# Three rotating PSUM banks for transposed probabilities and one bank for the values

### What does this kernel compute?

```python
def attend(q, k, v, scale):
    s = jnp.einsum('bqhd,bkhd->bhqk', q, k).astype(jnp.float32) * scale
    p = jax.nn.softmax(s, axis=-1).astype(v.dtype)
    return jnp.einsum('bhqk,bkhd->bqhd', p, v)
...
        s_loc = jnp.einsum('bwhd,brwkhd->bhwrk', qr, kn).astype(jnp.float32) * NA_SCALE
        s_loc = (s_loc + bias.astype(jnp.float32)).reshape(B, H, GRID_W, kr * kc)
        s_ctx = jnp.einsum('bwhd,bchd->bhwc', qr, k_ctx).astype(jnp.float32) * NA_SCALE
        p = jax.nn.softmax(jnp.concatenate([s_loc, s_ctx], axis=-1), axis=-1).astype(v.dtype)
```

### Which lines change?

The transposed probabilities of a chunk come in pieces (latent keys, context keys), numbered through; piece number n goes to place n mod 3, the places being both banks of `pmid` and the second bank of `psum2`. A transposition waits for the `pt_lo` of three pieces before, and the two chains of semaphores for latent and context pieces become one. The values of a pair are multiplied in one piece at every second step, one step later than the first half of before, always into the first bank of `psum2`, and wait until the pair before has been scaled (`a_out`). ScalarE's copy of a finished pair stands behind the exponential of the step, and VectorE's addition and scaling behind the `pt_lo` of the step. `attention_scores` holds the matmuls for the scores, unchanged.

```diff
+        def turn_no(l, c):
+
+            return ATT_C0[l] + c + latent_parts(l, c)
+
+        TURN_PLACES = [pmid[:, 0:512], pmid[:, 512:1024], psum2[:, 512:1024]]
+
+        def turned_at(number, a, b):
+
+            return TURN_PLACES[number % 3][:, 0:b - a].rearrange("p (k q) -> p k q", q=P)
...
+        def turn_part(eng, l, c, m):
+
+            keys = chunk_info(l, c)[4]
+            a, b = keys[m]
+            number = turn_no(l, c) + m
+            eng.wait_ge(a_exp, ATT_C0[l] + c + 1)
+            wait_if(eng, a_ptl, number - 2)
+            for k in range(a // P, b // P):
+                last = eng.transpose(turned_at(number, a, b)[:, k - a // P, :], prob[:, c % 3, k * P:(k + 1) * P], ident[:, :])
+            last.then_inc(a_t, 1)
+
+        def weigh_values(eng, l, b):
+
+            c0 = ATT_C0[l]
+            kind, i, j, q0, keys = chunk_info(l, 2 * b)
+            tiles = [[k for k in range(TOK // P) if k >= SEQ // P or 0 <= k - near(kind, x)[0] < near(kind, x)[1]]
+                     for x in (q0, q0 + P)]
+            kc = sorted(set(tiles[0] + tiles[1]), key=lambda k: (k >= SEQ // P, not all(k in t for t in tiles), k))
+            wait_if(eng, a_out, c0 // 2 + b)
+            eng.wait_ge(a_rsum, c0 + 2 * b + 2)
+            for h in range(2):
+                eng.transpose(psum2[:, (2 + h) * P:(3 + h) * P], stat[:, (2 * b + h) % STATS, 2:3].broadcast_to([P, P]),
+                              ident[:, :])
+            eng.wait_ge(a_ptl, turn_no(l, 2 * b + 2))
+            vals = v_both[:, :, 2 * i + j, :] if kind == "mla" else vn_both[i][:, :, j, :]
+            both = psum2[:, 0:2 * P].rearrange("p (c q) -> p c q", c=2)
+            for k in kc:
+                c1, c2 = [h for h in range(2) if k in tiles[h]][0], [h for h in range(2) if k in tiles[h]][-1] + 1
+                dst, slots = both[:, c1:c2, :], slice(2 * (b % 2) + c1, 2 * (b % 2) + c2)
+                ph, pl = pt_hi[:, k, slots, :], pt_lo[:, k, slots, :]
+                first, end = k == kc[0], k == kc[-1]
+                if first:
+                    eng.matmul(dst, vals[:, k, :], ph, start=True, stop=False)
+                last = eng.matmul(dst[0:V_DIM], vals[:, k, 0:V_DIM], pl, start=False, stop=False)
+                if not first:
+                    last = eng.matmul(dst, vals[:, k, :], ph, start=False, stop=end)
+            last.then_inc(a_pv, 1)
...
+                parts = len(chunk_info(l, s - 2)[4]) if 2 <= s < n + 2 else 0
                 if s < n:
...
-                if 2 <= s < n + 2:
-                    c = s - 2
-                    keys = chunk_info(l, c)[4]
-                    eng.wait_ge(a_exp, c0 + c + 1)
-                    for a, b in keys:
-                        part = a // SEQ
-                        if part == 0:
-                            wait_if(eng, a_latent_lo, latent_parts(l, c))
-                        else:
-                            wait_if(eng, a_ptl, c0 + c)
-                        for k in range(a // P, b // P):
-                            last = eng.transpose(pmid[:, k * P:(k + 1) * P], prob[:, c % 3, k * P:(k + 1) * P], ident[:, :])
-                        last.then_inc((a_latent_t, a_t)[part], 1)
-                if s >= 4:
-                    b, part = (s - 4) // 2, s % 2
-                    kind, i, j, q0, keys = chunk_info(l, 2 * b)
-                    tiles = [[k for k in range(TOK // P) if k >= SEQ // P or 0 <= k - near(kind, x)[0] < near(kind, x)[1]]
-                             for x in (q0, q0 + P)]
-                    kc = sorted(set(tiles[0] + tiles[1]), key=lambda k: (k >= SEQ // P, not all(k in t for t in tiles), k))
-                    if part == 0:
-                        eng.wait_ge(a_ptl, c0 + 2 * b + 2)
-                        wait_if(eng, a_out, c0 // 2 + b - 1)
-                        eng.wait_ge(a_rsum, c0 + 2 * b + 2)
-                        for h in range(2):
-                            at = (b % 2) * 512 + (2 + h) * P
-                            eng.transpose(psum2[:, at:at + P], stat[:, (2 * b + h) % STATS, 2:3].broadcast_to([P, P]),
-                                          ident[:, :])
-                    vals = v_both[:, :, 2 * i + j, :] if kind == "mla" else vn_both[i][:, :, j, :]
-                    both = psum2[:, (b % 2) * 512:(b % 2) * 512 + 2 * P].rearrange("p (c q) -> p c q", c=2)
-                    for k in kc[:len(kc) // 2] if part == 0 else kc[len(kc) // 2:]:
-                        c1, c2 = [h for h in range(2) if k in tiles[h]][0], [h for h in range(2) if k in tiles[h]][-1] + 1
-                        dst, slots = both[:, c1:c2, :], slice(2 * (b % 2) + c1, 2 * (b % 2) + c2)
-                        ph, pl = pt_hi[:, k, slots, :], pt_lo[:, k, slots, :]
-                        first, end = k == kc[0], k == kc[-1]
-                        if first:
-                            eng.matmul(dst, vals[:, k, :], ph, start=True, stop=False)
-                        last = eng.matmul(dst[0:V_DIM], vals[:, k, 0:V_DIM], pl, start=False, stop=False)
-                        if not first:
-                            last = eng.matmul(dst, vals[:, k, :], ph, start=False, stop=end)
-                    if part:
-                        last.then_inc(a_pv, 1)
...
+                    attention_scores(eng, l, s)
+                for m in range(parts):
+                    turn_part(eng, l, s - 2, m)
+                if s >= 5 and s % 2:
+                    weigh_values(eng, l, (s - 5) // 2)
...
@@ -2156,28 +2171,25 @@
                     if c >= 4:
                         eng.wait_ge(a_pv, c0 // 2 + (c - 4) // 2 + 1)
                     kind, _, _, q0, keys = chunk_info(l, c)
-                    for a, b in keys:
+                    for number, (a, b) in enumerate(keys, turn_no(l, c)):
                         d = moved(kind, q0, a)
-                        if a < SEQ:
-                            eng.wait_ge(a_latent_t, latent_parts(l, c) + 1)
-                        else:
-                            eng.wait_ge(a_t, c0 + c + 1)
-                        eng.activation(pt_hi[:, (a + d) // P:(b + d) // P, c % 4, :],
-                                       pmid[:, a:b].rearrange("p (k q) -> p k q", q=P),
-                                       ACT.Copy).then_inc(a_latent_hi if a < SEQ else a_pth, 1)
-                if s >= 5 and s % 2 and s < n + 4:
-                    b = (s - 5) // 2
-                    kind, i, j, q0, _ = chunk_info(l, 2 * b)
-                    r, other, bank = slice(j * 64, j * 64 + 64), slice(64 - j * 64, 128 - j * 64), (b % 2) * 512
-                    eng.wait_ge(a_pv, c0 // 2 + b + 1)
-                    eng.activation(y_f[r, i if kind == "mla" else 4 + i, q0:q0 + 2 * P], psum2[other, bank:bank + 2 * P],
-                                   ACT.Copy).then_inc(a_copied, 1)
+                        eng.wait_ge(a_t, number + 1)
+                        eng.activation(pt_hi[:, (a + d) // P:(b + d) // P, c % 4, :], turned_at(number, a, b),
+                                       ACT.Copy).then_inc(a_pth, 1)
                 if s < n:
                     kind, i, j, q0, keys = chunk_info(l, s)
                     a, b = keys[0][0], TOK
                     eng.wait_ge(a_max, c0 + s + 1)
-                    wait_if(eng, a_t, c0 + s - 2)
+                    if s >= 3:
+                        eng.wait_ge(a_t, turn_no(l, s - 2))
                     eng.activation(prob[:, s % 3, a:b], pair[s % 2][:, a:b], ACT.Exp, bias=stat[:, s % STATS, 0:1], accum_out=stat[:, s % STATS, 1:2]).then_inc(a_exp, 1)
+                if s >= 5 and s % 2 and s < n + 4:
+                    b = (s - 5) // 2
+                    kind, i, j, q0, _ = chunk_info(l, 2 * b)
+                    r, other = slice(j * 64, j * 64 + 64), slice(64 - j * 64, 128 - j * 64)
+                    eng.wait_ge(a_pv, c0 // 2 + b + 1)
+                    eng.activation(y_f[r, i if kind == "mla" else 4 + i, q0:q0 + 2 * P], psum2[other, 0:2 * P],
+                                   ACT.Copy).then_inc(a_copied, 1)
...
@@ -2220,6 +2232,15 @@
                     eng.tensor_tensor(h_lo[:, k, 0:w], y_src(k, w), h_hi[:, k, 0:w].bitcast(F32), ALU.subtract)\
                        .then_inc(y_lo_done, 1)
 
+        def turned_lo(eng, l, c, m):
+
+            kind, _, _, q0, keys = chunk_info(l, c)
+            a, b = keys[m]
+            number, d = turn_no(l, c) + m, moved(kind, q0, a)
+            eng.wait_ge(a_pth, number + 1)
+            eng.tensor_tensor(pt_lo[:, (a + d) // P:(b + d) // P, c % 4, :], turned_at(number, a, b),
+                              pt_hi[:, (a + d) // P:(b + d) // P, c % 4, :].bitcast(F32), ALU.subtract).then_inc(a_ptl, 1)
+
         def attention_dve(eng, l):
 
             c0, n = ATT_C0[l], n_chunks(l)
@@ -2233,28 +2254,17 @@
                     a, b = chunk_info(l, s)[4][0][0], TOK
                     eng.wait_ge(a_s, c0 + s + 1)
```

(62 more changed lines are left out.)

### Where does the old version spend its time?

One profiled execution on the slowest core, in us unless ns is written; L12 is line 12 of the kernel. 1 busy time (PEld: TensorE's weight loads), 2 busy tenths in 40 slices (PEclk: granted clock), 3 DMA queues, 4 the chain that ended last, 5 costly groups with the idle time before them and its releaser, 6 DMA issues.

```text
span 2887.6 us, 42480 instructions
## 1 busy us (share of the span) xinstructions
PE 2807.2 (97%) x16327; PEld 2646.7 (92%) x16327; DVE 1482.7 (51%) x2293; ACT 947.4 (33%) x1526; POOL 263.3 (9%) x279
## 2 busy tenths in 40 slices
PE   7999999999988899999999999999999998999999
PEld 5999999989977789999999999999998987888887
DVE  6554355455477665533553555245346587633332
ACT  3221122233388642211222322112224388532231
POOL 1000000031234210000000100000003234000000
PEclk9999999999999999999999999999999999999999
DMA  6433243223100224322442234133223201233333
GB/s 224 135 122 99 82 137 122 82 63 78 32 14 12 79 74 134 124 85 81 137 133 58 88 117 134 55 123 117 72 65 87 58 14 46 81 95 107 90 100 90
DMA packets 361092, 262.99 MB, mean 91 GB/s; under 512 B 11086, under 2 KB 339188, under 8 KB 359952
## 3 DMA queue, kind: packets, MB, share of 16 engines
q1 hardware_dynamic: 359440, 256.86, 29.5%
q10 hardware_dynamic: 896, 4.46, 0.4%
q0 software_dynamic: 640, 0.09, 0.0%
HBM read 255.08 MB, written 2.10 MB: 89 GB/s over the span
## 4 chain that ended last, share of the span: by engine, by line
PE 89%; ACT 4%; DVE 3%; issue 2%; POOL 1%; DMA 0%; SPq 0%; POOLq 0%; ACTq 0%; DVEq 0%
PE pair L427 24%; PE pair L428 24%; PE pair L435 24%; PE pair L1311 2%; PE pair L1313 2%; PE pair L1312 2%; PE pair L682 2%; PE pmid L2109 2%; PE pair L683 2%; PE pair L684 2%; ACT prob L2180 1%; ACT pt_hi L2165 1%; DVE pt_lo L2254 1%; PE psum L2134 1%; PE psum L2136 1%
## 5 line engine op out<-in xcount | busy, mean ns | idle before, releaser
L427 PE MATMUL pair<-h_lo,w_hi 128*128 128x384 f32 (+1 forms) x2656 | 906.4, 343 | 0.7 <-ACT sg L1102 0.4
L428 PE MATMUL pair<-h_hi,w_hi 128*128 128x384 f32 (+1 forms) x2656 | 905.4, 343 | 0.0
L427 PEld LDWEIGHTS pair<-h_lo,w_hi 128*128 128x128 f32 x2656 | 498.5, 188 | 22.8 <-issue 0.6
L428 PEld LDWEIGHTS pair<-h_hi,w_hi 128*128 128x128 f32 x2656 | 498.8, 188 | 21.3
L403 DVE TENSOR_TENSOR w_lo<-w_raw,w_hi 128x1024 fp32r<-128x1024 f32 (+1 forms) x262 | 349.0, 1332 | 324.5 <-ACT w_hi L396 321.3
L435 PE MATMUL pair<-h_hi,w_lo 128*128 128x384 f32 (+1 forms) x2656 | 513.8, 343 | 0.0
L435 PEld LDWEIGHTS pair<-h_hi,w_lo 128*128 128x128 f32 x2656 | 463.4, 188 | 20.6
L396 ACT ACTIVATE w_hi<-w_raw 128x1024 fp32r<-128x1024 f32 (+1 forms) x262 | 296.2, 1131 | 539.8 <-PE pair L435 507.4
L427 PE MATMUL pair<-s_lo,w_hi 128*128 128x384 f32 (+1 forms) x1100 | 377.7, 343 | 0.0
L428 PE MATMUL pair<-s_hi,w_hi 128*128 128x384 f32 (+1 forms) x1100 | 377.2, 343 | 0.0
L949 DVE SCALAR_TENSOR_TENSOR pmid<-mod_raw,cs_rows 128x1024 f32<-128x1024 f32 x256 | 315.3, 1232 | 74.8 <-DMA mod_raw<-in_w_mod_rows 58.1
(11 more groups left out here) (310 smaller groups left out, 3603.3 us busy)
## 6 DMA issues: line engine op xcount, KB each, us to landing
mod_raw<-in_w_mod_rows SPq DMA_DIRECT2D x64, 1024.0 KB, 4.9
w_raw<-in_w_ffn_gate SPq DMA_DIRECT2D x88, 512.0 KB, 3.8
w_raw<-in_w_ffn_up SPq DMA_DIRECT2D x88, 512.0 KB, 3.8
w_raw<-in_w_ffn_down SPq DMA_DIRECT2D x64, 704.0 KB, 4.6
w_raw<-in_w_in SPq DMA_DIRECT2D x32, 512.0 KB, 4.0
w_raw<-in_w_out SPq DMA_DIRECT2D x12, 512.0 KB, 4.2
w_raw<-in_w_q_up SPq DMA_DIRECT2D x8, 576.0 KB, 4.1
mod_first<-in_w_mod ACTq DMA_DIRECT2D x4, 1024.0 KB, 9.2
```

The source lines that it names most:

```text
L427: eng.matmul(dst, wh, rl, start=k == 0, stop=False)
L428: eng.matmul(dst, wh, rh, start=False, stop=False)
```

### How fast was the old version?

| | before |
|---|---|
| time, median of 3 runs | 2893.85 us (2892.34 to 2894.07) |
| the profiled execution | 2889.44 us, span 2887.6 us |
| mean granted TensorE clock | 0.996 |
| PE busy | 2807.2 us (97%) |
| DVE busy | 1482.7 us (51%) |
| ACT busy | 947.4 us (33%) |
| waits of PE for pt_lo (L2254) at L2109, 812 to 1015 us | 20.8 us in 31 waits |
| the same, 2335 to 2470 us | 3.1 us in 10 waits |

### Did it help?

Slower: a run takes 1.2% more time than it did.

| | before | after |
|---|---|---|
| time, median | 2893.1 us (4 runs) | 2926.94 us (4 runs, 2925.48 to 2929.89) |
| ratio | | 1.0121, 95% interval 1.0103 to 1.0138 |
| the profiled execution | 2889.44 us, span 2887.6 us | 2926.42 us, span 2924.6 us |
| first update of xT behind the attention of layer 0 | at 996.36 us | at 1020.16 us |
| the same behind layer 1 | at 2473.29 us | at 2510.22 us |

The change made the kernel about 34 us slower. In the profiled executions the spans differ by 37.0 us: 23.8 us came with the attention of layer 0 and 13.1 us with that of layer 1 (2510.22 - 2473.29 - 23.8). Between the two the distance stays at 23.8 us, so the large products are as they were. The lengths of pairs and heads are taken between the starts of VectorE's maxima (chunks 5 and 29 of layer 1, 6 and 48 of layer 0).

A forecast was written before the change was run, and what follows sets the result against it. TensorE was taken to set the pace, with a new loop through the values' one bank: about 8.5 us in layer 1, some 3 in layer 0, 2 for splits, perhaps 2 given back; 12 us slower, 2906 us, 8 in 10 between 2894 and 2919.

The forecast's parts named there:

- a round through VectorE's scaling: Layer 1, full pairs: values wait for scaling of the pair before; 5.8 us a pair against 5.25, about 8.5 us more.
- the maximum: VectorE's maximum in the layer 1 loop, between the scores and pt_lo, put at 0.87 us.
- The other terms: Layer 1 loop: scores 1.25 us, pt_lo 1.0, addition and multiplication 0.8, back 0.15, sums and values twice 0.79 and some 0.14.
- layer 0 would lose only some 3 us more: Layer 0, every third pair a context pair: roughly 15.0 us a head against 14.6, some 3 us over eight heads.
- 2 us for ScalarE's splits: ScalarE's splits of the next head's operands now delay the loop directly, 2 us or so.
- The neighbourhood heads: Attention heads estimated to come out about even after the change.
- the time could fall if TensorE's idle time in layer 0 were halved: Layer 0, if the loop has more slack: some 11 us less, about 2883 us; faster by over 0.2% had chance 0.12.
- the third bank removes waits for pt_lo: Transpositions on TensorE: most waits for pt_lo go, but nothing is left to gain where TensorE is nearly full.
- the single bank is what closes the round: One bank for values: pair b's values start only after pair b-1 is scaled, now behind maximum and pt_lo; 5.8 us a pair.

### Why was the prediction right in direction and too small in size?

**The main cause of the measured outcome.** The values of a pair of chunks are multiplied in one piece at every second step, where there had been two halves at two steps. Put alone into the kernel before, with all banks and orders of before, this took 2927.45 us against 2891.14 (ratio 1.0130, 1.0113 to 1.0147); the whole change took 1.0121 (1.0103 to 1.0138). That the totals are so close is in part luck: the change lost 23.8 us in layer 0 and 13.1 in layer 1, the one piece alone 19.4 and 17.0, by rounds through other banks. Every kernel run with the one piece was 14 to 38 us slower than the kernel before, and with the halves kept the new order on VectorE alone cost 4 us. The rest of the change with the values in two halves was not run, so what the one piece costs inside the changed kernel is not measured.

How it costs this much is read from the traces and is not shown by a run of its own. Before, each step had half of the values on TensorE (0.8 to 0.9 us) between its transpositions and the next scores, while VectorE did its maximum, scaling and pt_lo. With the one piece all 1.7 us stand at one step, in a place where VectorE runs out of work, as the next scores come behind them (it sat idle 0.86 us ahead of the maximum at 2390.43 us, and 0.26 us ahead of the maximum at 2353.14 us before). In the step after, TensorE has too little to do while VectorE catches up: maximum 0.96, pt_lo 1.02, addition and multiplication 0.9 us. On this reading the waits that the profile names after the change (25.2 and 15.4 us for the scaled pair) are where the loss shows, and the one piece is what opens it. With other banks or orders it showed as waits for pt_lo or for the exponential. That the scores stand behind the values is not all of it: with the next scores put ahead of the values, and all else as in the changed kernel, the wait for the scaled pair fell from 25.2 to 4.7 us in layer 0 and from 15.4 to 2.6 in layer 1, but the kernel took 2929.42 us.

**That full pairs would be slowed by a round through VectorE's scaling: right, and somewhat too short.** The forecast was 5.8 us a pair against 5.25, the profile has 5.99 against 5.24, and 6.04 in the pair of layer 1 from the scores at 2389.18 us to those at 2395.22. The term that was too small is the maximum. It was put at 0.87 us, the distance to the next operation before. In the round pt_lo starts 1.13 us after the maximum starts, since it waits 0.17 us more for pt_hi, which stands behind a copy and a split on ScalarE. The other terms held within 0.05 us each. Layer 1 became 13.1 us longer where 8.5 were forecast.

**That layer 0 would lose only some 3 us more, with 2 us for ScalarE's splits: wrong, and this is the step that failed.** Layer 0 lost 23.8 us. The forecast was 15.0 us a head against 14.6. Measured were 17.13 against 14.91, by seven heads 15.5 us. The neighbourhood heads, which had been called even, are 4.4 us longer (from the maximum of chunk 48 to that of chunk 71, 54.6 against 50.2 us), and from there to the first update of xT it is 19.05 us against 14.6; with 0.6 us less at the start that makes the 23.8 us. The count took each step on VectorE as ready when its turn came. The trace shows VectorE waiting for ScalarE in the step behind the values of a context pair: pt_lo at 872.37 us started after 0.83 us of idle, as pt_hi stood behind an exponential and the copy of the pair, and that round took 5.74 us (from scores at 870.15 to scores at 875.89) where the count had 5.0 us a pair on the mean.

The heads did not lose alike. Those that start with chunks 6, 18 and 30 became 1.7 to 1.9 us longer, those that start with chunks 12, 24 and 36 3.3 to 3.6 us, and the one that starts with chunk 42 not at all (in it the kernel before has a fall of the clock, near 926 us). In the heads of chunks 12 and 24 a split of 0.95 us (`na_hi`, of the bias table of the neighbourhood heads) also stands ahead of pt_hi in that step, so VectorE waits 1.66 us and TensorE 1.61 (the first line is from the step of 872.37 us, the others from the head of chunk 24):

```profile
872.37 0.69 DVE L2241 TENSOR_TENSOR pt_lo<-pmid,pt_hi 128x512 fp32r<-128x512 f32 x1 [0.83 <-ACT pt_hi L2177]
...
888.06 0.95 ACT L2196 ACTIVATE na_hi<-na_tt 128x896 fp32r<-128x896 f32 x1
...
889.52 0.69 DVE L2241 TENSOR_TENSOR pt_lo<-psum,pt_hi 128x512 fp32r<-128x512 f32 x1 [1.66 <-ACT pt_hi L2177]
...
890.36 0.41 PE L2108 MATMUL psum<-ident,prob 128*128 128x128 f32 x2 [1.61 <-ACT prob L2185]
```

Before, the same split stood in the same step (at 880.95 us), and VectorE waited 0.75 us behind it. The allowance of 2 us for ScalarE's splits was far too small for such delays over eight heads.

**That the time could fall if TensorE's idle time in layer 0 were halved: it did not.** Between 817 and 860 us TensorE was idle 5.1 us before and 7.5 us after.

**The clock was not thought of.** TensorE's granted clock fell to the lower of its two levels (1.2 of 2.4 GHz) five times in the attention of layer 0 after the change, and twice before. In windows of 4 us, with PEclk behind the figure of POOL, two of the falls look like this:

```profile
852.00:856.00 4.00, 2.16 (x15) 1.34 (x13) 2.31 (x6) 3.85 (x10) 1.74 (x1) 1.00 0.00 0
856.00:860.00 4.00, 3.31 (x15) 3.28 (x16) 2.13 (x6) 1.06 (x4) 0.35 (x1) 0.61 0.00 0
...
1004.00:1008.00 4.00, 1.65 (x13) 1.46 (x14) 3.42 (x7) 2.19 (x4) 0.00 (x0) 0.88 0.00 0
1008.00:1012.00 4.00, 4.00 (x15) 3.52 (x16) 2.41 (x4) 1.57 (x3) 0.00 (x0) 0.50 0.00 0
```

In the fall near 858 us the matmuls on values start 0.21 us apart (857.93, 858.15, 858.36), at full clock 0.12. The falls near 858, 890 and 925 us lie in the three heads that lost most. In that of chunk 24 the sums' transpositions and the twelve matmuls on values behind the long wait took 2.97 us (from 891.52 to the next scores at 894.49), against 1.68 us at full clock (874.21 to 875.89). The last fall lies in the 4.4 us that the end of the attention lost. Summed over the windows between 812 and 1032 us, the shortfall is 10.2 us of full clock after and 3.4 us before, so by this estimate at most 6.8 of the 23.8 us in layer 0, and less where TensorE would have waited anyway. The runs don't show what it cost on its own.

**That the third bank removes waits for pt_lo, and that this brings little: right for the first, open for the second.** The waits fell from 20.8 to 2.9 us in layer 0. But the worth of the third bank depends on the rest: with the values in one piece and the old order on VectorE, three places against two gave 14.9 us (2905.39 against 2920.26). In the kernel before it was not tried: there the values of the pairs use both banks of `psum2`.

**That the single bank is what closes the round: true of the changed kernel, not of the cause.** The prediction named the round through the one bank and took the one piece as a part of it. With scaling put back ahead of pt_lo the changed kernel took 2905.39 us, 21.5 us less, so in it that round does set the pace. But with two banks for the values, two places for the transposed probabilities and the one piece kept, it still took 2912.91 us.

The Trainium skill, "PSUM — Partial Sum Buffer", section "Engine vs sequencer instructions", says that ScalarE and VectorE queues are strictly first in, first out, and that matmuls start and complete in program order. The trace agrees: at 2389.18 us the scores start only when the last matmul on values has started, 0.12 us before, though they wait for nothing else. "Perfetto Trace Analysis" of the Trainium skill, section "Matmuls", advises that independent groups of matmuls rotate through different PSUM banks, so that the evacuation of one overlaps the next. The 14.9 us for the third place agree with it for the transpositions. The values lost their second bank for it, and with the one piece and the order on VectorE that came with the change this made the waits of 25.2 and 15.4 us.

What stays open: the kernel with two banks for each purpose and the new orders (2912.91 us) is 14.5 us faster than the kernel before with the one piece alone (2927.45). It differs in the order on VectorE, the order on ScalarE and the rotation of pieces over the two banks, and these were not told apart. Nor was the change run with the values in two halves.

### What carries over to other kernels?

Where several engines work in a pipeline on few buffers, look at what an engine has to do between giving a result away and needing the answer, step by step, not on the mean of two steps. To gather the work of two steps in one piece leaves the sum as it was and can take the cover from the other step; here 14 matmuls in one piece, alone in the kernel before, cost 36 us. When a wait is removed and the time stays, read the next wait: other orders and other banks with the one piece kept moved it from the scaled pair to pt_lo and to the exponential, and none came back to the time before. Add up the whole round from the trace, with the queues of all engines on it, also the one that seemed to have time left.

### What was not expected of the hardware?

The granted clock of TensorE fell behind stretches in which TensorE had paused. Between 1004 and 1008 us it was busy 1.65 of 4 us, and from 1008 to 1012 the granted clock was 0.50 with TensorE busy all the time. Between 852 and 856 us, just ahead of another fall, TensorE was busy 2.16 of 4 us, and the clock was 0.61 of full speed over the next 4 us. No single wait of TensorE ahead of these two falls was longer than 1.81 us. Not every such stretch brought one: between 940 and 944 us TensorE was busy 2.21 of 4 us, and the granted clock stayed at 1.00 until 956 us. The changed kernel had five such falls in layer 0, the changed kernel with scaling ahead of pt_lo two (near 855 and 991 us), and the kernel before with the values in one piece alone three (near 890, 942 and 972 us), though it took as long as the changed kernel. This speaks for the falls as the smaller part of the loss; no run shows it by itself.
